# Later write-backs of four weight matrices, a reordered end of the first mixer, and roots moved to ScalarE, in a hybrid decoder layer

## The edit

`back`, the use in which a tile is written to the scratch, becomes: `w_out` 2 (was 1), the first five tiles of `w_in` in their order 3 (was 2), every second tile of `w_down` 3 (was 2), every fourth of `w_gate` 2 (was 1). All uses up to `back` are casts from float32.

```diff
-        back = {"in": 1 + (IN_W.index(ti) < 5 if mat == "in" else 0), "down": 2, "up": 1 + ti % 3}.get(mat, 1)
+        late_in = mat == "in" and IN_W.index(ti) < 5
+        back = {"in": 3 if late_in else 1, "out": 2, "down": 2 + ti % 2, "up": 1 + ti % 3, "gate": 1 + (ti % 4 == 3)}[mat]
```

The end of the first mixer (block 0) has its steps in another order, and the first norm of block 2 stands two or one rounds later in the FFN stage of block 1:

```diff
     yield from at("mx", 3)
+    yield from at("n2s", 1)
     yield from at("op", 2)
-    yield from at("n2s", 1)
+    yield from at("n2q", 2)
     yield from at("n2b", 0)
-    yield from at("n2q", 2)
+    yield from at("n2b", 1)
+    yield from at("n2s", 2)
     yield from at("op", 3)
     yield from at("n2q", 3)
-    yield from at("n2b", 1)
-    yield from at("n2s", 2)
     yield from at("n2b", 2)
...
-            first = (9, 12, 14, 17)[s]
+            first = (11, 13, 16, 18)[s] if t == 1 else (9, 12, 14, 17)[s]
```

In block 0 the transposes of both norms get banks of their own, and the casts around the first norm are issued at other steps. The last part's eviction (first norm in block 0, second norm in all blocks) is cut into two halves, and the matmuls that read it begin after the first:

```diff
+        def n1_bank(t, s):
+            return s if t == 0 else s % 2
+        def n2_bank(t, s):
+            return 2 if t == 0 and s % 2 == 1 else 1
...
-                return (0, 2, 2, 2)[step[2]]
+                return (0, 1, 2, 4)[step[2]]
...
                     if c == 0:
-                        e.wait_ge(a_n2, n_s(t, 3))
+                        e.wait_ge(a_n2, n_s(t, 2))
+                        e.wait_ge(a_n2h, t + 1)
...
                         for kc in range(KC):
+                            if c == 0 and not up and kc == 4:
+                                e.wait_ge(a_n2, n_s(t, 3))
...
+                    if s < 3:
+                        e.activation(out=vT[:, :, cols(s)], in_=src, func=AF.Copy).then_inc(a_n2, 1)
+                    else:
+                        e.activation(out=vT[:, 0:4, cols(s)], in_=src[:, 0:4, :], func=AF.Copy).then_inc(a_n2h, 1)
+                        e.activation(out=vT[:, 4:8, cols(s)], in_=src[:, 4:8, :], func=AF.Copy).then_inc(a_n2, 1)
```

The inverse roots of the first norm of block 0 and of the final norm of block 7, on GpSimd before (`rstd`, `rstd_halves`), are done by ScalarE as Ln and Exp:

```diff
+                        e.activation(out=stat[:, 4 * s + 1:4 * s + 2], in_=stat[:, 4 * s:4 * s + 1], func=AF.Ln, bias=EPS).then_inc(a_e1, 1)
+                        e.wait_ge(a_e1, s + 1)
+                        e.activation(out=stat[:, 4 * s + 1:4 * s + 2], in_=stat[:, 4 * s + 1:4 * s + 2], func=AF.Exp, scale=-0.5).then_inc(a_r1, 1)
...
+                elif kind == "n1q" and t == 0:
+                    if step[2] < 3:
+                        e.wait_ge(d_x0[step[2]], 16)
```

More of the change, by code:

```diff
@@ L491, in build_nc @@
         a_fA, a_fB, a_fC, a_fX, a_eb = sem("a_fA"), sem("a_fB"), sem("a_fC"), sem("a_fX"), sem("a_eb")
+        a_n1h, a_n2h, a_e1, a_r1, a_ef, a_rf = sem("a_n1h"), sem("a_n2h"), sem("a_e1"), sem("a_r1"), sem("a_ef"), sem("a_rf")
         a_gs, a_ktok, a_e2, a_r2 = sem("a_gs"), sem("a_ktok"), sem("a_e2"), sem("a_r2")
@@ L622, in _ @@
                     e.wait_ge(v_n1, n_s(t, s))
-                    if s >= 2:
+                    if s >= 2 and t > 0:
                         e.wait_ge(a_n1, n_s(t, s - 2))
@@ L626, in _ @@
                         e.wait_ge(v_down, n_dadd(t - 2, 1, 1, 0))
-                    norm_T(ubf[s % 2], s % 2, p_n1)
+                    norm_T(ubf[s % 2], n1_bank(t, s), p_n1)
                 elif kind == "in":
@@ L632, in _ @@
                     if name == IN_CH[0]:
-                        e.wait_ge(a_n1, n_s(t, 3))
+                        if t == 0:
+                            e.wait_ge(a_n1h, 1)
+                        e.wait_ge(a_n1, n_s(t, 3 if t > 0 else 2))
                     free = bank_free(t, name)
@@ L648, in _ @@
                         for kc in range(KC):
+                            if t == 0 and name == IN_CH[0] and kc == 4:
+                                e.wait_ge(a_n1, n_s(t, 3))
                             m = e.matmul(ps[bank], lhsT=w[:, kc, c0:c0 + P], rhs=uT[:, kc, :], start=(kc == 0), stop=(kc == KC - 1))
@@ L796, in _ @@
                     e.wait_ge(v_n2, n_s(t, s))
-                    if s > 0:
+                    if s > 0 and t > 0:
                         e.wait_ge(a_n2, n_s(t, s - 1))
+                    elif s > 1:
+                        e.wait_ge(a_n2, n_s(t, s - 2))
                     e.wait_ge(v_st, n_kv(t, 3 if t == 0 else min(s + 1, 3), 1))
-                    norm_T(ubf[s % 2], 1, p_n2)
+                    norm_T(ubf[s % 2], n2_bank(t, s), p_n2)
                 elif kind == "gu":
@@ L850, in _ @@
                         free = (qtT, ktT)[s // 2][:, 2 * (s % 2):2 * (s % 2) + 2, :]
-                        square(xt[xb][:, s, :], free.rearrange("p h t -> p (h t)"), 4 * s, a_q1)
+                        e.activation(out=free.rearrange("p h t -> p (h t)"), in_=xt[xb][:, s, :], func=AF.Square, scale=1.0 / 32, accum_out=stat[:, 4 * s:4 * s + 1]).then_inc(a_q1, 1)
+                        e.wait_ge(a_q1, s + 1)
+                        e.activation(out=stat[:, 4 * s + 1:4 * s + 2], in_=stat[:, 4 * s:4 * s + 1], func=AF.Ln, bias=EPS).then_inc(a_e1, 1)
+                        e.wait_ge(a_e1, s + 1)
+                        e.activation(out=stat[:, 4 * s + 1:4 * s + 2], in_=stat[:, 4 * s + 1:4 * s + 2], func=AF.Exp, scale=-0.5).then_inc(a_r1, 1)
                     else:
@@ L857, in _ @@
                     e.wait_ge(p_n1, n_s(t, s))
-                    e.activation(out=uT[:, :, cols(s)], in_=psb(s % 2), func=AF.Copy).then_inc(a_n1, 1)
+                    src = psb(n1_bank(t, s))
+                    if t > 0 or s < 3:
+                        e.activation(out=uT[:, :, cols(s)], in_=src, func=AF.Copy).then_inc(a_n1, 1)
+                    else:
+                        e.activation(out=uT[:, 0:4, cols(s)], in_=src[:, 0:4, :], func=AF.Copy).then_inc(a_n1h, 1)
+                        e.activation(out=uT[:, 4:8, cols(s)], in_=src[:, 4:8, :], func=AF.Copy).then_inc(a_n1, 1)
                 elif kind == "in":
@@ L929, in _ @@
                     e.wait_ge(v_down, n_dadd(t, 0, s // 2, s % 2))
-                    square_half(xt[xb][:, s, :], ubf[s % 2], 0, 32 + 4 * s)
-                    e.wait_ge(v_down, n_dadd(t, 1, s // 2, s % 2))
-                    square_half(xt[xb][:, s, :], ubf[s % 2], 1, 32 + 4 * s).then_inc(a_qf, 1)
+                    n = 32 + 4 * s
+                    first = square_half(xt[xb][:, s, :], ubf[s % 2], 0, n)
+                    if t == NT - 1:
+                        first.then_inc(a_ef, 1)
+                        e.wait_ge(a_ef, 3 * s + 1)
+                        e.activation(out=stat[:, n + 3:n + 4], in_=stat[:, n:n + 1], func=AF.Identity, bias=EPS).then_inc(a_ef, 1)
+                    e.wait_ge(v_down, n_dadd(t, 1, s // 2, s % 2))
+                    square_half(xt[xb][:, s, :], ubf[s % 2], 1, n).then_inc(a_qf, 1)
+                    if t == NT - 1:
+                        e.wait_ge(a_ef, 3 * s + 2)
+                        e.wait_ge(a_qf, n_s(t, s))
+                        e.activation(out=stat[:, n + 1:n + 2], in_=stat[:, n + 2:n + 3], func=AF.Ln, bias=stat[:, n + 3:n + 4]).then_inc(a_ef, 1)
+                        e.wait_ge(a_ef, 3 * s + 3)
+                        e.activation(out=stat[:, n + 1:n + 2], in_=stat[:, n + 1:n + 2], func=AF.Exp, scale=-0.5).then_inc(a_rf, 1)
                 elif kind == "n2q":
@@ L952, in _ @@
                     e.wait_ge(p_n2, n_s(t, s))
-                    e.activation(out=vT[:, :, cols(s)], in_=psb(1), func=AF.Copy).then_inc(a_n2, 1)
+                    src = psb(n2_bank(t, s))
+                    if s < 3:
+                        e.activation(out=vT[:, :, cols(s)], in_=src, func=AF.Copy).then_inc(a_n2, 1)
+                    else:
+                        e.activation(out=vT[:, 0:4, cols(s)], in_=src[:, 0:4, :], func=AF.Copy).then_inc(a_n2h, 1)
+                        e.activation(out=vT[:, 4:8, cols(s)], in_=src[:, 4:8, :], func=AF.Copy).then_inc(a_n2, 1)
                 elif kind == "cva":
@@ L993, in _ @@
                     ready, done, nw, n = (g_r1, v_n1, 0, 4 * s + 1) if kind == "n1s" else (a_r2, v_n2, 1, 16 + 4 * s + 1)
-                    e.wait_ge(ready, n_s(t, s))
+                    if kind == "n1s" and t == 0:
+                        e.wait_ge(a_r1, s + 1)
+                    else:
+                        e.wait_ge(ready, n_s(t, s) - (4 if kind == "n1s" else 0))
                     if kind == "n1s" and t == 0 and s >= 2:
@@ L1074, in _ @@
                     s = step[2]
-                    e.wait_ge(g_rf, n_s(t, s))
+                    if t < NT - 1:
+                        e.wait_ge(g_rf, n_s(t, s))
+                    else:
+                        e.wait_ge(a_rf, s + 1)
                     for part in (slice(0, D),) if t < NT - 1 else (slice(0, 512), slice(512, D)):
@@ L1113, in rstd @@
             def rstd(n, have, e1, r1, count):
-                e.wait_ge(have, count)
+                e.wait_ge(have, count + 4)
                 e.tensor_scalar(out=stat[:, n + 1:n + 2], in0=stat[:, n:n + 1], scalar1=1.0 / D, scalar2=EPS, op0=ALU.mult, op1=ALU.add).then_inc(e1, 1)
@@ L1161, in _ @@
```

(7 more changed lines are left out.)

## The computation

```
u = rmsnorm(x, w1);  proj = u @ w_in            # 1024 -> 2816
# head group 1 (HGRN2, 4 heads of 128): a gated linear recurrence
S_t = diag(f_t) S_{t-1} + k_t v_t^T;  o_t = S_t^T q_t      # k = 1 - f
o_hg = rmsnorm(o) * silu(g)
# head group 2: attention, 8 query heads, 2 key heads, window 128, sinks
o_att = softmax_with_sink(q k^T / 8, band) @ v
h = x + concat(o_hg, o_att) @ w_out
v = rmsnorm(h, w2)
gate = causal_conv3(v @ w_gate)                 # 1024 -> 2816
h = h + (silu(gate) * (v @ w_up)) @ w_down
out = rmsnorm(h, w3)                            # x is (8, 4096, 1024) float32
```

## Baseline

| | before |
|---|---|
| time, median of 3 runs | 1599.72 us (1550.71 to 1737.55) |
| the profiled execution: time / span of its slowest core | 1547.51 / 1546.0 us |
| TensorE busy | 1467.6 us (95%) |
| VectorE / ScalarE / GpSimd busy | 906.5 / 810.0 / 213.6 us |
| chain that ended last, by engine | PE 85%, DMA 9%, others 6% |
| HBM read / written | 258.60 / 41.94 MB |
| weight reloads from the scratch / write-backs | 304 / 47 tiles recorded |

### One profiled run, no edit

One profiled execution on the slowest core, in us unless ns is written; L12 is line 12 of the kernel. 1 busy time (PEld: TensorE's weight loads), 2 busy tenths in 40 slices (PEclk: granted clock), 3 DMA queues, 4 the chain that ended last, 5 costly groups with the idle time before them and its releaser, 6 DMA issues.

```text
span 1546.0 us, 27153 instructions; the slowest of 8 cores (1537.2 to 1546.0 us)
## 1 busy us (share of the span) xinstructions
PE 1467.6 (95%) x8374; PEld 706.4 (46%) x8534; DVE 906.5 (59%) x1545; ACT 810.0 (52%) x1573; POOL 213.6 (14%) x440
## 2 busy tenths in 40 slices
PE   5869979998999999999999999999999999999997
PEld 2434434443444444444454444544444444444443
DVE  2566644575655775557655675566665576555752
ACT  5654545454654557445573556645565455744431
POOL 4301103021030211101020010201102020110100
PEclk9989999999999999999999999999999999999999
DMA  9999994499745974338532574328642295433741
GB/s 189 222 225 200 200 231 107 85 237 293 170 138 139 279 262 143 103 115 280 165 116 89 197 253 137 103 76 269 219 146 67 95 320 167 144 103 120 235 123 55
DMA packets 73868, 263.53 MB, mean 170 GB/s; under 512 B 8192, under 2 KB 8320, under 8 KB 73600
## 3 DMA queue, kind: packets, MB, share of 16 engines
q1 hardware_dynamic: 54720, 193.61, 39.1%
q0 software_dynamic: 19008, 68.17, 21.7%
HBM read 258.60 MB, written 41.94 MB: 194 GB/s over the span
## 4 chain that ended last, share of the span: by engine, by line
PE 85%; DMA 9%; issue 2%; ACT 1%; DVE 1%; POOL 1%; SPq 0%; DVEq 0%; POOLq 0%; ACTq 0%
PE ps L820 35%; PE ps L778 19%; PE ps L649 12%; PE ps L792 7%; DMA wsl<-w_in 5%; PE ps L645 4%; DMA xt<-x 2%; PE ps L613 2%; DMA wsl<-wscr 2%; PE ps L677 1%; PE ps L694 1%; DMA out<-xt 1%; PE ps L734 1%; PE ps L758 1%; PE ps L641 1%
## 5 line engine op out<-in xcount | busy, mean ns | idle before, releaser
L820 PE MATMUL ps<-shared,wsl 128*128 128x512 bf16 x2753 | 612.4, 381 | 10.7 <-DVE actT L1093 5.4
L820 PEld LDWEIGHTS ps<-shared,wsl 128*128 128x128 bf16 x2816 | 275.1, 98 | 336.0 <-issue 14.6
L778 PE MATMUL ps<-wsl,actT 128*128 128x512 bf16 x1376 | 319.5, 379 | 1.7
L960 ACT ACTIVATE shared<-ps,csts 128x512 f32<-128x512 f32 x176 | 136.6, 776 | 256.4 <-PE ps L820 256.2
L649 PE MATMUL ps<-uT,wsl 128*128 128x512 bf16 x1062 | 242.7, 384 | 12.6 <-DMA wsl<-wscr 7.7
L1083 DVE SCALAR_TENSOR_TENSOR shared<-ps,csts,shared 128x511 f32<-128x511 f32 x176 | 131.5, 747 | 113.4 <-ACT carry L963 113.4
L778 PEld LDWEIGHTS ps<-wsl,actT 128*128 128x128 bf16 x1408 | 132.5, 98 | 141.8 <-issue 1.7
L649 PEld LDWEIGHTS ps<-uT,wsl 128*128 128x128 bf16 x1088 | 105.0, 99 | 143.2 <-issue 26.1
L1085 DVE SCALAR_TENSOR_TENSOR shared<-ps,csts,shared 128x510 f32<-128x510 f32 x176 | 131.8, 749 | 18.7 <-DVE shared L1083 0.5
L999 DVE SCALAR_TENSOR_TENSOR ubf<-xt,stat,nw3s 128x1024 bf16<-128x1024 f32 x64 | 82.2, 1284 | 95.7 <-POOL stat L1117 58.4
L910 ACT ACTIVATE Sbf<-Sst 128x512 bf16<-128x512 f32 x64 | 39.9, 624 | 117.2 <-DVE Sst L1053 117.2
(11 more groups left out here) (120 smaller groups left out, 1640.4 us busy)
## 6 DMA issues: line engine op xcount, KB each, us to landing
wsl<-wscr SPq DMA_DIRECT2D x304, 512.0 KB, 5.2
wscr<-wsl SPq DMA_DIRECT2D x47, 512.0 KB, 11.5
xt<-x POOLq DMA_DIRECT2D x28, 512.0 KB, 7.9
out<-xt POOLq DMA_DIRECT2D x28, 512.0 KB, 8.4
wsl<-w_up POOLq DMA_DIRECT2D x21, 512.0 KB, 25.0
wsl<-w_down POOLq DMA_DIRECT2D x20, 512.0 KB, 8.9
wsl<-w_in POOLq DMA_DIRECT2D x16, 512.0 KB, 27.5
wsl<-w_gate POOLq DMA_DIRECT2D x11, 512.0 KB, 28.8
```

What stands on the lines that cost most here:

```text
L778: m = e.matmul(ps[bank], lhsT=actT[:, c, cols(s)], rhs=w[:, fc, :], start=(c == 0), stop=(c == NFC - 1))
L820: m = e.matmul(ps[bank], lhsT=w[:, kc, cols(c % 2)], rhs=vT[:, kc, :], start=(kc == 0), stop=(kc == KC - 1))
L960: e.activation(out=cA[c % 2], in_=src, func=AF.Identity, scale=convw[:, c, 2:3], bias=convb[:, c:c + 1])
```

## On the chip

Run time went down by 0.71%.

| | before | after |
|---|---|---|
| time, median of 4 runs | 1575.83 us (1550.71 to 1737.55) | 1539.01 us (1538.35 to 1539.78) |
| ratio of undisturbed runs, 95% interval | | 0.9929 [0.9911, 0.9947] |
| span of the profiled execution, slowest core | 1546.0 us | 1536.7 us |
| mean span of its 8 cores | 1540.9 us | 1533.3 us |
| TensorE busy | 1467.6 us | 1467.2 us |

The account below looks back on a forecast made before the run. TensorE sets the time, busy 1467.6 of 1546.0 us, so only idle time and slow stretches can be won. Gains of 18.5 us less 4 for new casts give 14 us off 1547.5: 1533 us, range 1514 to 1554.

Parts of the forecast that it names:

- the 7.7 us of waits on reloads: First period: six write-backs of 512 KB leave full DMA engines, shortening two TensorE waits for reloaded w_in; 4 us counted.
- The later norm of block 2: Block 2's norm, asked for two rounds later: about 7 of TensorE's 10.6 us wait for its scaled input go.
- The charge for the new casts: Second period, DMA share 0.74: returning write-backs and six more casts should mostly hide; 4 us taken off the sum.
- The first mixer: Block 0, 50 to 100 us: new norm order and second PSUM bank give 4 us by overlap, 2 us of clock.
- The start: Program start: two GpSimd steps of 1.02 and 0.55 us become ScalarE steps; 1.5 us together with the end.
- The last root: Program end: as many GpSimd steps as at the start become ScalarE steps; 1.5 us together with the start.
- The danger I named: Second and third periods: moved casts, write-backs crowd; weights late, TensorE loses net 35 us: 1582 us; over 2% slower 0.04.

## Afterwards

### Why the prediction was right or wrong

The forecast was a gain of 14 us on a profiled execution of 1547.5 us, or 0.94%, and a time of 1533 us; measured were 0.71% [0.53%, 0.89%] and 1539.0 us. Part of the miss is the base: the executions of before behind that ratio took 1547.5 to 1551.9 us, and I had subtracted from the lowest. Direction and total were near, but by luck: one step rested on a misread wait, the largest gain was sized at a third, and the errors cancelled.

**The main cause** of the gain is that the w_in tiles of block 1 are reloaded earlier. The stretch from its first w_in to its first w_down matmul fell from 55.8 to 44.1 us (mean of the cores), which is what it takes in later blocks. I had read only the 7.7 us of waits on reloads there, laid them to full DMA engines and counted 4 us. Three things were missing. First, SyncE issues in order: before, write-backs of five w_in tiles stood in its list with the reloads, two of them ahead of the first, each waiting for a cast that takes 33 us (mean) to land. With these write-backs put back at their old place in the changed kernel, the first reload went out at 184.1 us and not at 172.0, and 6.3 us of the stretch returned; with the same write-backs issued behind the reloads, none (44.1 us). Second, w_out's four write-backs left the first period: with w_out and w_gate put back the first reload went out at 182.5 us and the stretch took 51.1 us, with w_gate alone 175.7 and 44.3. (Before the change, with both, it went out at 191.6.) Here the trace points to bytes: the last cast of block 0 ahead of these reloads is issued at 152 to 153 us in all of them and lands at 170.4 us in the changed kernel and at 182.0 with w_out and w_gate put back. No run put w_out back alone, so its share is not settled. Third, the granted clock, which I did not count: it was 0.93 over 50 us there with the waits (core 0) and is 1.00 without them, worth up to 3.5 us.

**The later norm of block 2**, asked for one or two rounds later and counted at 7 us, is worth nothing that can be measured: without it the kernel took 0.9932 of the time before, with it 0.9929. The step that failed is the reading of the wait. I took the 10.6 us that TensorE waits once for a scaled norm input to be block 2's; the trace has it at the start of the program, where TensorE's first work, the transposes of block 0's own first norm, starts 10.60 us into the span. What block 2's norm cost stands in another row, 5.4 us in which TensorE waits for VectorE, itself held for that norm's root; the whole FFN of block 1 took 81.5 us, and that of later blocks 77.6 to 78.1, so about 4 us were to be won. They were not won, since the landing of x did not stay where it was: TensorE reached that stage 11.5 us earlier, but x, loaded only after block 0's output has been stored, now landed 47.6 us after the start of block 1's FFN for 39.6 before. The last transposes of the norm came 86.9 us after that start with the delay and 87.5 without.

**The charge for the new casts**, 4 us, was too small and in the wrong place. I had argued from a mean DMA share of 0.74 over 200 us. That share is a mean of a mixer at 0.42 (250 to 300 us) and of an FFN whose first 50 us were full (9 tenths in nearly every slice): there stores, x and weights already shared busy engines. Two w_gate tiles, cast and written back there, made that stage 7.0 us longer (88.5 for 81.5); with w_gate alone written back in its first use it took 81.4, and the whole kernel 0.9893 of the time before, better than the change itself. The Trainium skill, "DMA: Bandwidth & Descriptors", section "Issuing engines are not separate DMA queues", says that DMAs of all issuing engines interleave on the same 16 DMA engines and that issuing from several saves only sequencer time, usually small beside the DMA. The trace agrees on the first: GpSimd's output stores took a median of 19.6 us beside the gate tiles' traffic and 16.4 without it. The second no run here tries: the 6.3 us that the order on SyncE cost went on waiting for casts in its list, not on issuing.

The five w_in tiles that are cast once more, in block 2, go with a w_in stage of 45.7 us there for 44.1, a loss of 1.6. Over the five kernels that cast them a third time it took 44.4 to 47.3 us, in the two that wrote them back in their second use 43.9.

**The first mixer**, counted at 6 us with its clock, gave 0.6 (92.8 for 93.4 us from the first w_in to the first FFN matmul), about what two runs of the same code differ by (0.5). One wait took the place of another: before, the transposes of the second norm waited 4.4 us for ScalarE's evictions, and now they wait 3.9 us for VectorE's scale. From 50 to 75 us TensorE was busy 20.7 us for 19.7 (mean of the cores), but from 75 to 100 us the granted clock was 0.73 for 0.77, where I had expected it to rise.

**The start** is 0.8 us later, not earlier: the roots left GpSimd, but the first w_in matmul came at 21.0 us for 20.1 (rounded). The fourth part of block 0's x landed at 15.5 us for 13.0 (mean of the cores), while GpSimd, which no longer stops for the roots, issued its fourth w_in cast at 12.7 us for 16.6. That these casts slow x is likely and was not tested.

**The last root** I counted as half of 1.5 us; the end came 4.6 us earlier (44.6 for 49.2 us from the last w_down stage on). The sum took the root's own steps, and the program did not end with them: GpSimd's closing drain takes 8.4 us after its last work, and the end waited for it. With that root alone put back on GpSimd, the tail took 49.2 us again.

The danger I named, casts and write-backs that crowd the second and third periods, took back 8.6 of the 16.3 us gained; I had priced its worst case at 35. In the second period it was mostly x that came late, and not the weights.

### What to carry to other kernels

A queue that issues in order and waits for data is a resource of its own: look in the list of issues for what stands ahead of the late transfer, since a reordering there can be worth as much as taking bytes away. When a transfer is moved out of a full stage, read the DMA share of the very stage it moves into, and what is loaded there on the critical path; a mean over the period hides it. Before a wait from a table is spent in a sum, find out when it happened: the longest wait of a line may belong to another block, or to the start of the program. Give the last work of a program to an engine that closes quickly; here that was worth some 4 us.

### What the hardware showed that was not expected

GpSimd's closing drain lasted 8.4 us on each of the 8 cores of the kernel before and began right behind its last root; in the changed kernel, where it began near 1440 us, behind GpSimd's last issue of an output store, it lasted 10.0 to 10.9 us, off the path. In the kernel before, that of TensorE took 4.1 us, of VectorE 1.4, of ScalarE 0.7, and of SyncE 7 ns.
